# Four parts in a fused two-layer backbone kernel: scan scalings, projection's norm, first weights, gate product

## What was changed

Part one, scan: ScalarE scales the transposed keys, in four instructions per unit behind its copy of the GLA keys, and multiplies the mLSTM state by its decay, in two.

```diff
-                    nc.scalar.copy(kdt[:, d, :], ps[:, TR, 2 * P:3 * P]).then_inc(a_kdt, 1)
+                    nc.scalar.copy(kdt[:, d, :], ps[:, TR, 2 * P:3 * P])
+                    for h in range(NH):
+                        x = nc.scalar.activation(kw[:, d, h, :], ps[:, TR, h * HD:(h + 1) * HD], ACT.Copy, scale=tg[:, n, 3, d, h:h + 1])
+                    x.then_inc(a_k, 1)
...
                         nc.scalar.copy(og[:, n, :], ps[:, OG, 0:256]).then_inc(a_og, 1)
+                    if u == 0:
+                        act.wait_ge(v_init, 1)
+                    act.wait_ge(pe_og, u + 1)
+                    for j in range(2):
+                        x = nc.scalar.activation(Sm[:, d, j, :], Sm[:, d, j, :], ACT.Copy, scale=dcol[:, 2 * d + j, n:n + 1])
+                    x.then_inc(a_dec, 1)
                     if u + 2 < U:
                         decays(u + 2)
                         keys(u + 2)
...
-                    dve.wait_ge(a_kdt, u + 1)
                     if u >= 2:
                         dve.wait_ge(pe_u, u - 1)
-                    nc.vector.tensor_tensor(kw[:, d, :, :], ps[:, TR, 0:2 * P].rearrange("p (h c) -> p h c", c=HD),
-                                            bc(tg[:, n, 3, d, :], HD), ALU.mult).then_inc(v_kw, 1)
...
-                    step(nc.vector.tensor_tensor(Sm[:, d, :, :], Sm[:, d, :, :], bc(dcol[:, 2 * d:2 * d + 2, n], 130), ALU.mult))
+                    dve.wait_ge(v_up, u + 1)
...
+                    dve.wait_ge(a_dec, u + 1)
                     nc.vector.tensor_tensor(Sm[:, d, :, :], Sm[:, d, :, :], dsm[:, :, :], ALU.add).then_inc(v_st, 1)
```

In the conditioning stage:

```diff
+                    if i == 1:
+                        sp.dma_start(x0, io["xT"][:, :, 0:N0]).then_inc(x_ld, 16)
+                for p in range(RAW):
+                    sp.dma_start(raw[:, p, :], io["w_in_packed"][0, PIECE_OF["conv"] + p]).then_inc(w_ld, 16)
+                sp.wait_ge(w_ld, 16 * RAW)
...
+                for k in range(1, KD):
+                    pool.wait_ge(sq_ready, k + 1)
+                    if k > 1:
+                        pool.wait_ge(sq_used, k - 1)
+                    nc.gpsimd.tensor_tensor(total, sq[:, 0, :] if k == 1 else total, sq[:, k, :], ALU.add).then_inc(sq_used, 1)
...
+                    if i == NCK - 1:
+                        pe.wait_ge(sq_used, KD - 1)
+                        nc.tensor.matmul(ps[:, 6, :N0], S["c"]("ones"), total, start=True, stop=True).then_inc(var_done, 1)
                     modulation_rows(nc, S, wring[:, i, :, :], ps[:, i % 2, :]).then_inc(mm_done, 1)
...
+                    if i == 1:
+                        act_e.wait_ge(x_ld, 16)
+                        for k in range(KD):
+                            nc.scalar.activation(sq[:, k, :], x0[:, k, :], ACT.Square).then_inc(sq_ready, 1)
+                act_e.wait_ge(var_ready, 1)
+                nc.scalar.activation(rstd, rstd, ACT.Sqrt).then_inc(sd_ready, 1)
...
+                    if i == NCK - 1:
+                        dve.wait_ge(var_done, 1)
+                        nc.vector.tensor_scalar(rstd, ps[:, 6, :N0], 1.0 / D, EPS, ALU.mult, ALU.add).then_inc(var_ready, 1)
...
+                dve.wait_ge(sd_ready, 1)
+                nc.vector.reciprocal(rstd, rstd).then_inc(rst, 1)
```

In the projection:

```diff
                     t0, n = GROUPS[g]
-                    if g:
-                        sp.wait_ge(hl_ready, KD * g)
-                    sp.dma_start(h[:, :, :n], src[:, :, t0:t0 + n]).then_inc(xl[g], 16)
-
-                load_x(0)
+                    sp.dma_start(xs[g], io["xT"][:, :, t0:t0 + n]).then_inc(xl[g], 16)
...
                     if p >= RAW:
                         sp.wait_ge(split, p - RAW + 1)
-                    sp.dma_start(raw[:, p % RAW, :], io["w_in_packed"][l, PIECE_OF[name] + i]).then_inc(wl[p % RAW], 16)
+                        sp.dma_start(raw[:, p % RAW, :], io["w_in_packed"][l, PIECE_OF[name] + i]).then_inc(wl[p % RAW], 16)
...
-                    if name == "conv" and i == 3 and g < 2:
+                    if l == 0 and name == "conv" and i == 3 and g < 2:
                         load_x(g + 1)
...
-                for k in range(KD):
-                    square(0, k)
-                deviation(0)
...
+                    if l == 0 and g:
+                        dve.wait_ge(xl[g], 16)
                     for k in ks:
-                        nc.vector.scalar_tensor_tensor(out=h[:, k, :n], in0=h[:, k, :n], scalar=gmod[:, l, 0, cond(g), k:k + 1],
+                        nc.vector.scalar_tensor_tensor(out=h[:, k, :n], in0=xs[g][:, k, :], scalar=gmod[:, l, 0, cond(g), k:k + 1],
                                                        in1=rstd[:, :n], op0=ALU.mult, op1=ALU.mult).then_inc(scaled, 1)
...
-                mean_square(0)
-                inverse(0)
                 scale(0, range(KD))
```

In the second dense stage:

```diff
                     if f == 8:
-                        sp.dma_start(x[:, :, t0:t0 + n], S["xT_d"][:, :, t0:t0 + n]).then_inc(xl[g], 16)
+                        sp.dma_start(xs[g], S["xT_d"][:, :, t0:t0 + n]).then_inc(xl[g], 16)
...
+                for p in range(RAW):
+                    sp.dma_start(raw[:, p, :], io["w_in_packed"][1, PIECE_OF["conv"] + p]).then_inc(w_ld, 16)
                 for half in range(2):
                     store(len(GROUPS) - 1, half)
+                sp.wait_ge(w_ld, 16 * RAW)
...
+                pe.wait_ge(added, KD * (len(GROUPS) - 1) + 1)
+                pe.wait_ge(sq_used, KD - 1)
+                nc.tensor.matmul(ps[:, 0, :N0], S["c"]("ones"), total, start=True, stop=True).then_inc(var_done, 1)
...
+                for k in range(1, KD):
+                    pool.wait_ge(sq_ready, k + 1)
+                    if k > 1:
+                        pool.wait_ge(sq_used, k - 1)
+                    nc.gpsimd.tensor_tensor(total, sq[:, 0, :] if k == 1 else total, sq[:, k, :], ALU.add).then_inc(sq_used, 1)
...
+                    if g == 1 and 4 <= f < 4 + KD:
+                        act.wait_ge(added, f - 3)
+                        nc.scalar.activation(sq[:, f - 4, :], xs[0][:, f - 4, :], ACT.Square).then_inc(sq_ready, 1)
+                act.wait_ge(var_ready, 1)
+                nc.scalar.activation(rstd, rstd, ACT.Sqrt).then_inc(sd_ready, 1)
...
+                dve.wait_ge(var_done, 1)
+                nc.vector.tensor_scalar(rstd, ps[:, 0, :N0], 1.0 / D, EPS, ALU.mult, ALU.add).then_inc(var_ready, 1)
+                dve.wait_ge(sd_ready, 1)
+                nc.vector.reciprocal(rstd, rstd).then_inc(rst, 1)
+                dve.wait_ge(rst, 1)
```

```diff
-                    act.wait_ge(dnd, b * NP + (NP + 2))
-                    act.wait_ge(yfree, b + 1)
-                    nc.scalar.copy(y[:, :, :], ps[:, Y0:Y0 + 4, :].rearrange("p (i b) t -> p i (b t)", i=2)).then_inc(yev, 1)
                     nc.scalar.activation(warm[:, :], S["c"]("one"), ACT.Silu)
...
+                dve.sem_inc(yev, 1)
...
+                    dve.wait_ge(g2_ld, 16)
+                    dve.wait_ge(dnd, b * NP + (NP + 2))
+                    dve.wait_ge(yfree, b + 1)
+                    nc.vector.tensor_tensor(y[:, :, :], ps[:, Y0:Y0 + 4, :].rearrange("p (i b) t -> p i (b t)", i=2),
+                                            g2[:, :].unsqueeze(1).to_broadcast([P, 2, D]), ALU.mult).then_inc(yev, 1)
...
                     step(nc.vector.scalar_tensor_tensor(out=y[:, n, 0, :], in0=y[:, n, 1, :], scalar=R["gate"][:, 1, n:n + 1],
                                                         in1=y[:, n, 0, :], op0=ALU.mult, op1=ALU.add))
-                    step(nc.vector.tensor_tensor(y[:, n, 0, :], y[:, n, 0, :], g2[:, :], ALU.mult))
```

```diff
-        x = ph.sb("x", [P, 3, D])
+        x = ph.sb("x", [P, NX, D])
...
-                    sp.dma_start(xT[:, :, n * P:(n + 1) * P], S["xT_d"][:, :, CTX + n * P:CTX + (n + 1) * P]).then_inc(xl[n], 16)
...
-                    sp.dma_start(io["out"][0, n * P:(n + 1) * P, :], x[:, n % 3, :]).then_inc(st[n % 3], 16)
-                for s in range(3):
-                    sp.wait_ge(st[s], 16 * len(range(s, NX, 3)))
+                    sp.dma_start(io["out"][0, n * P:(n + 1) * P, :], x[:, n, :]).then_inc(st, 16)
+                sp.wait_ge(st, 16 * NX)
...
-                    pe.wait_ge(xl[n], 16)
+                    pe.wait_ge(xl[n // 4], 16)
...
+                for h in range(2):
+                    t = slice(h * 4 * P, (h + 1) * 4 * P)
+                    act.dma_start(xT[:, :, t], S["xT_d"][:, :, CTX + h * 4 * P:CTX + (h + 1) * 4 * P]).then_inc(xl[h], 16)
...
-                    if n >= 3:
-                        dve.wait_ge(st[n % 3], 16 * (n // 3))
-                    nc.vector.tensor_tensor(x[:, n % 3, :], y[:, n, 0, :], ps[:, 2 * (n % 3):2 * (n % 3) + 2, :].rearrange("p b t -> p (b t)"), ALU.add).then_inc(xr, 1)
+                    nc.vector.tensor_tensor(x[:, n, :], y[:, n, 0, :], ps[:, 2 * (n % 3):2 * (n % 3) + 2, :].rearrange("p b t -> p (b t)"), ALU.add).then_inc(xr, 1)
```

(63 more changed lines are left out.)

67 lines of the change are left out of this document (30 added, 37 removed).

## The computation

```python
h = modulate(rmsnorm(x, norm_mix_g[l]), sh1, sc1)
...
parts = split_cols((h @ w_in).astype(F32))
...
# mLSTM scan, one chunk of tokens after the other
upd_c = jnp.einsum('bhnl,bhnld,bhnlv->bhndv', w_k, k, v)
c_new = a[..., None, None] * c_st + g[..., None, None] * uc
...
# layer 1, then the end
x = x + g2 * moe_ffn(h, moe_router[i], moe_w_gate[i], moe_w_up[i], moe_w_down[i])
...
return rmsnorm(x, final_norm_g)
```

## Baseline

| What | Value |
| --- | --- |
| median of 3 runs | 5229.01 us (5227.7 to 5229.94) |
| the profiled execution's own time | 5224.78 us |
| its span | 5223.1 us |
| granted TensorE clock, mean of the span | 0.959 |
| busy over the span | PE 93%, PEld 76%, DVE 55%, ACT 42%, POOL 7% |
| 503 to 533 us (scan of layer 0, first half) | PE 27.75, DVE 29.13, ACT 9.07, POOL 20.02 us busy |
| 533 to 563 us (the same scan, second half) | PE 26.14, DVE 29.17, ACT 8.30, POOL 11.60 us busy |
| two successive scan units, first half | 505.97 to 512.08 us: 6.11 us |
| two successive scan units, second half | 548.52 to 555.60 us: 7.08 us |
| first matmul of the projection | layer 0: 55.1 us; layer 1: 1789.57 us |
| copy of an expert unit's output, ScalarE (L2273) | 15 of 1.89 us, the last at 5138.1 us |
| VectorE's idle time after an expert unit's end | 10.24 us, at 2624.8 us |

### Its profile

How to read it: one execution, slowest core, us unless ns; L and a number is a source line. 1 busy time by engine, 2 the same in 40 slices (tenths; PEclk the granted TensorE clock), 3 DMA queues, 4 the chain that set the end, 5 groups by cost and what they waited for, 6 DMA issues and landing times. The chain is left out here.

```text
span 5223.1 us, 61645 instructions
## 1 busy us (share of the span) xinstructions
PE 4834.2 (93%) x23048; PEld 3962.5 (76%) x23049; DVE 2889.9 (55%) x2875; ACT 2186.8 (42%) x2290; POOL 364.9 (7%) x343
## 2 busy tenths in 40 slices
PE   6998779999999799787899999999999999999994
PEld 5876657888888677565788888888888888888883
DVE  4369732111143446775854559974795544467476
ACT  3343322111132333333643457763674443456364
POOL 1004210000000100331000000000000000000001
PEclk8998889999999899888999999999999999999996
DMA  5321354223165432124965569985896555568576
GB/s 203 112 83 49 142 202 130 95 84 109 65 228 179 144 120 76 55 81 166 349 226 191 197 228 378 381 314 180 307 377 250 186 202 189 202 237 325 193 286 244
DMA packets 274867, 1014.16 MB, mean 194 GB/s; under 512 B 32496, under 2 KB 117808, under 8 KB 190400
## 3 DMA queue, kind: packets, MB, share of 16 engines
q1 hardware_dynamic: 260304, 956.27, 50.6%
q0 software_dynamic: 10992, 40.90, 2.1%
q10 hardware_dynamic: 3456, 15.47, 0.8%
HBM read 959.26 MB, written 53.30 MB: 194 GB/s over the span
## 5 line engine op out<-in xcount | busy, mean ns | idle before, releaser
L2116 PE MATMUL ps<-moe_gate_up_hi,moe_xh 128*128 128x512 f32 x2464 | 962.4, 391 | 4.4 <-DVE moe_gate_up_lo L2292 4.4
L2116 PE MATMUL ps<-moe_gate_up_hi,moe_xl 128*128 128x512 f32 x2464 | 961.5, 390 | 0.0
L2292 DVE TENSOR_TENSOR moe_gate_up_lo<-moe_wst,moe_gate_up_hi 128x2048 fp32r<-128x2048 f32 x424 | 952.0, 2283 | 16.6 <-ACT moe_gate_up_hi L2199 16.6
L2116 PE MATMUL ps<-moe_gate_up_lo,moe_xh 128*128 128x512 f32 x2464 | 959.5, 389 | 0.0
L2199 ACT CAST moe_gate_up_hi<-moe_wst 128x2048 fp32r<-128x2048 f32 x424 | 791.5, 1923 | 10.6 <-issue 6.6
L2395 DVE TENSOR_TENSOR moe_down_lo<-moe_wst,moe_down_hi 128x2048 fp32r<-128x2048 f32 x210 | 480.0, 2289 | 159.3 <-ACT moe_down_hi L2237 158.6
L2401 DVE TENSOR_TENSOR norm<-moe_sil,ps 128x512 f32<-128x512 f32 x210 | 143.5, 683 | 745.0 <-ACT moe_sil L2243 745.0
L2116 PEld LDWEIGHTS ps<-moe_gate_up_hi,moe_xh 128*128 128x128 f32 x2464 | 463.2, 188 | 101.5 <-DVE moe_gate_up_lo L2292 6.3
L2243 ACT ACTIVATE moe_sil<-ps 128x512 f32<-128x512 f32 x210 | 125.5, 598 | 984.0 <-PE ps L2116 983.9
L2116 PEld LDWEIGHTS ps<-moe_gate_up_hi,moe_xl 128*128 128x128 f32 x2464 | 463.0, 188 | 96.6
L2116 PEld LDWEIGHTS ps<-moe_gate_up_lo,moe_xh 128*128 128x128 f32 x2464 | 463.2, 188 | 95.2
(11 more groups left out here) (383 smaller groups left out, 7566.2 us busy)
## 6 DMA issues: line engine op xcount, KB each, us to landing
moe_wst<-in_moe_packed SPq DMA_DIRECT2D x634, 1024.0 KB, 6.8
proj_w_raw<-in_w_in_packed SPq DMA_DIRECT2D x122, 512.0 KB, 3.4
down_wst<-in_ffn_w_down SPq DMA_DIRECT2D x66, 512.0 KB, 3.5
up_x<-in_ada_packed SPq DMA_DIRECT2D x12, 2048.0 KB, 8.4
ys_d<-moe_y POOLq DMA_DIRECT2D x15, 1024.0 KB, 4.4
tail_ada_w<-in_ada_packed SPq DMA_DIRECT2D x7, 2048.0 KB, 9.3
a_d<-up_a ACTq DMA_DIRECT2D x22, 640.0 KB, 3.0
FM<-in_w_out_packed SPq DMA_DIRECT2D x27, 512.0 KB, 4.4
```

The costliest lines, as they stand in the source:

```text
L2116: x = nc.tensor.matmul(ps[:, 2 * (q % 2) + i, :], xx[:, k, t], w[:, q % 2, k, :], start=(k == 0 and j == 0), stop=(k == KD - 1 and j == 2))
L2292: nc.vector.tensor_tensor(gul[:, q % 2, k, :], wst[:, slot(n), :].rearrange("p (k n) -> p k n", k=4), guh[:, q % 2, k, :].bitcast(F32), AL ...
```

## A guess before measuring

The prediction took VectorE to bound the scan, with TensorE's idle share limiting the gain. Its terms, 29 (scans) + 19 (layer 1's projection) + 12 (layer 0's) + 14 (final stage) - 2.4 (expert stage) = 72 us, gave 5157 us, range 5137 to 5184.

## On the chip

Run time went down by 1.5%.

| | before | after |
| --- | --- | --- |
| median | 5229.48 us (4 runs, 5227.70 to 5230.43) | 5149.85 us (4 runs, 5145.29 to 5151.57) |
| ratio, 95% interval | | 0.9847 [0.983, 0.9864] |
| the profiled execution's own time, its span | 5224.78, 5223.1 us | 5145.29, 5143.3 us |

The account below looks back on a forecast made before the run.

Parts of the forecast that it names:

- VectorE bounds the scan: Both scans: VectorE works 29.1 of 30 us; two products leaving it save about 15 us per scan, 29 for both.
- the size of a unit's gain: Scan units: about 0.4 us saved of a 6.1 us unit in the first half, 1.1 us in the second.
- the last ten: Scan: the output of the second direction was said to be added only in the last ten units.
- TensorE's idle time of 2.2 us in a stretch of 30: Scan's first half: TensorE's idle share, 2.2 of 30 us, was said to leave only about 0.4 us gain per unit.
- ScalarE has the idle time for it: Scan: ScalarE, busy 9.1 of 30 us, gains some 1.7 us of work per unit and has idle time for it.
- Layer 1's projection starts at the store's landing, 16 us earlier: Layer 1's projection: norm statistics done in the stage before, so first matmul near 1773.5 instead of 1789.6 us, 16 us earlier.
- The further 3 us: Layer 1's projection: a wait for weights behind a residual load goes too, some 3 us.
- Layer 0's projection, 12 us: Layer 0's projection: the same saves about 12 us, as norm's input and 1.5 MB of weights share the conditioning loads.
- The gate product, 2.4 us once and nothing in the expert loop: Expert stage: the product falls into a 10 us VectorE idle at each unit's end; only the last of 15 costs 2.4 us.
- The way to a slower kernel: Expert stage and scans: 15 products exposed (33 us), 40 scan units stretched by 1.7 us (68 us): 5285 us; slower, chance 0.01.
- The final stage, 14 of the 20 us that its rows show: Final stage: gate product and 10.2 us slot wait leave; gathers and wider loads may set the pace, so 14 of 20 us.

## Review

### Why the prediction was right in its sum and unequal in its terms

The forecast was 5157 us, 72 us faster; measured were 5149.85 us and 79.6 us. The main cause of the gain is the scan, where VectorE's work sets the pace and two of its products went to ScalarE (the scaling of the transposed keys, and the mLSTM state times its decay): with both put back on VectorE, and nothing else, the kernel took 5187.12 us, 37.3 us more. The second is the projection's start, 25.5 us ahead of its first matmuls in the two layers, and the third the final stage, 9.5 us. That the sum came so near is in part luck: the scans gave 9 us more than forecast, the projection's starts 5.5 and the end of the kernel 2 us less than theirs, and some 6.7 us of the traces' difference lie in stretches that vary by as much from kernel to kernel. (Two scans at 15 us would also have made 30, not 29.) By terms:

- **VectorE bounds the scan, and moving two products to ScalarE shortens it by 15 us each time, 29 in all: the right mechanism, sized too small.** The scans fell from 128.4 and 126.9 us to 108.4 and 108.8, 38.1 us. With only the keys put back the two took 17.6 us more, with only the decay 26.0, roughly as their shares of VectorE's time (8.3 and 14.6 us per scan before).
- **The step that failed is the size of a unit's gain**, put at 0.4 us in the first half and 1.1 us in the second. In the second half it was nearly right: the last eight intervals between units gave 1.2 us each in layer 0 and 1.1 in layer 1. The first three gave 5.3 and 3.8 us together, as two of those units add an output, which the prediction took to happen only in the last ten. The eight between gave 0.63 and 0.65 each instead of 0.4.
- **Why 0.4 was too little.** It came from TensorE's idle time of 2.2 us in a stretch of 30. But 1.7 us of this lay in the stretch's last 3.5 us, where another kind of unit had begun; a steady unit (one of a run of six that each meet a chunk for the first time) had TensorE counted as busy for 5.98 of 6.11 us. With the two products off VectorE that unit shrank to 5.60 us, with the same matmuls: TensorE's counted busy time itself fell by 0.4 us. Two units ahead of the steady ones came down to 5.1 and 5.3 us. TensorE did become the limit of the steady units, as forecast: it is busy for all of their 5.60 us, and they kept this length when the key scaling went back to VectorE.
- **The granted clock, which the prediction left out.** Its mean over a scan was 0.95 before and 1.00 after. Before, it fell to the lower level (0.50) at 569.9 us, in a unit in which TensorE was busy for 3.9 of 6.0 us, and the last unit up to the scan's end took 6.71 us; with both products on VectorE and a clock of 1.00 the same unit took 4.45. In layer 1 it was 5.76 us at 0.50, and 4.46 at 1.00 in the kernel whose GpSimd mask addition was cut. By these rows some 3.6 of the 38.1 us came with the clock. What decides when it falls, no run here took apart.
- **Stretching by GpSimd moved and did not leave.** VectorE's operations on two SBUF tensors took up to 1.33 us instead of 0.42 when a GpSimd tensor operation was running at their start; when GpSimd's mask addition was cut to one element in the kernel before, the decay went from 1.33 to 0.41 us in the same place. The prediction had this in its figures (731 ns for the decay on average), without the cause. With the two products gone the output's products got shorter (the first of them 861 ns on average before, 511 after), but two state updates got longer (648 to 765 and 635 to 750 ns). In the sum VectorE's other work took about 1 us more in layer 0's scan and 2 us more in layer 1's. The Trainium skill says in "GPSIMD Engine Reference", section Specifications, that GpSimd shares its SBUF interfaces with VectorE, with contention for VectorE instructions that have two SBUF inputs. This trace agrees: a product with one input from PSUM took 408 to 419 ns in all 40 cases before, beside GpSimd or not.
- **ScalarE has the idle time for it: right.** It went from 9.1 to 19.2 us of 30, and neither TensorE nor VectorE waited for it in the scan; four scaled copies of 64 columns take 0.93 us a unit, two of 130 columns 0.68.
- **Layer 1's projection starts at the store's landing, 16 us earlier: right.** 27.7 us from the last product matmul of the stage before to the first of the projection became 11.2, 16.4 us. With the first weights loaded late again, the start moved back by only 1.7 us; the rest belongs to the statistics made in the stage ahead and to the residual that is not loaded again, which no run took apart. The further 3 us, for a wait for weights behind the residual's load: a wait of 3.5 us there is gone from the trace, but the stretch got only 1.5 us shorter.
- **Layer 0's projection, 12 us: too large.** The first matmul came 9.1 us earlier, and the 2.5 in the stretch behind it are within what that stretch varies. Among the kernels with this part unchanged the first matmul stood between 43.9 and 48.4 us.
- **The gate product, 2.4 us once and nothing in the expert loop: right for the loop, too large at its end.** The loop took 2515.5 us both times, though 15 operations of 2.28 us went to VectorE. But the last one stands where ScalarE's copy of 1.89 us had stood, so it costs 0.4 us and not 2.4. The way to a slower kernel, 33 us exposed there and 68 in the scans, did not occur in any part.
- **The final stage, 14 of the 20 us that its rows show: only 9.5 came for it and the gate product together.** The reason given, that gathers and wider loads would set the pace, is right only in that a load did: it was its place in the queue and not the amount. The norm's weights had been put behind 4 MB of residual on ScalarE's queue and took 24 us to land; VectorE waited for them 9.8 us longer than for its rows. With that load first the kernel took 5141.55 us, and the stage 19.1 us less than before, so nearly all of the 20 us (9.8 of products and 10.2 of waiting for a store's slot) were there to be had.

### What to carry to other kernels

Look at what GpSimd does at the moment when a VectorE operation on two SBUF tensors takes much longer than its usual time, and expect that moving one operation away puts others beside GpSimd. An engine's busy share over a stretch gives no firm floor for the next limit: here the stretch mixed two kinds of units, and a unit counted as 98% busy still got 8% shorter. Compare the granted clock of a stretch before and after, as a part of the gain can come with it. When loads are moved to another queue or merged, check every small load that stands behind them: who waits for it may decide more than the merge saves.

### What the runs showed of the hardware

- VectorE's product of 128x260 floats from two SBUF tensors took 0.42 us where no GpSimd tensor operation ran, and in all but one case 0.53 to 1.33 us where one was running at its start; one of 128x256 took 0.42 to 0.43 and up to 1.30.
- In 94 of 95 such meetings in the scans before, the VectorE operation ended 0.28 to 0.29 us after the GpSimd operation. Where VectorE's started first, it kept 0.42 us and GpSimd's took 1.14 us instead of 1.04.
- With TensorE's granted clock at 0.50 the last unit of a scan took 6.71 and 5.76 us, at 1.00 it took 4.45 and 4.46.
- A load of 0.5 MB behind two of 2 MB on the same queue, beside gathers of 8 MB, landed after 24.1 us; ahead of them it took 3.8, and behind another of 0.5 MB, with the residual on another queue, 6.8.
- A product of 128x2048 floats with one input from PSUM took VectorE 2.28 us, where ScalarE's copy had taken 1.89.
